# Gate and up projections of a SwiGLU layer: 416 tokens stream past stationary weights, 128 tokens are held stationary while both weights stream past in 512 columns

## The chip, the core and the metric

The kernel runs on one core of one Trainium2 chip. The metric is the device time of one execution in microseconds (us), as the median of several runs. The engines are named as the profile names them: PE (TensorE, matmuls), PEld (TensorE's weight loads), DVE (VectorE), ACT (ScalarE), POOL (GpSimd) and SP (SyncE, which issues the weight DMAs).

## The reference

Two layers of a hybrid decoder work on 544 tokens (512 of a prompt, 32 of samples), model width 1024. The change touches the feed-forward block alone, whose hidden width is 2816:

```python
x = x + rmsnorm(m, g_post_mix)
h = rmsnorm(x, g_pre_ffn)
f = jax.nn.silu(h @ w_gate) * (h @ w_up)
x = x + rmsnorm(f @ w_down, g_post_ffn)
```

## The kernel before

**Layout and precision.** Activations lie transposed in SBUF: features on the 128 partitions, the 544 tokens along the row. Every operand of a projection is split into a rounded high part and a low remainder (`h_hi`, `h_lo`, `w_hi`, `w_lo`, type fp32r), and a product is three matmuls: high by high, high weights by low, low weights by high (lines 491 to 493). ACT makes the high parts and DVE the low ones (`split`, lines 892 and 1132, for weights).

**Tiling.** A unit is 512 rows by 256 columns of a weight (512 KB), loaded into one of four ring slots. `unit_half` multiplies a unit with half of the tokens, 272 columns: four row tiles `k`, two column tiles `ct`, three products, so 24 matmuls, each with a weight load of its own. A pair `j` is 256 hidden columns of gate and of up: four units (gate and up, rows in two parts `kh`), eight unit halves, 192 matmuls. There are eleven pairs in a layer. Gate writes PSUM banks 0 to 3, up banks 4 to 7, two for each half.

**After the matmuls of a pair.** DVE scales gate and up out of PSUM by `r_pre`, the reciprocal root of the pre-norm (`scaled_out`, line 1211; signals `gate_out`, `up_out`), ACT applies silu, DVE multiplies, ACT and DVE split the result into `f_hi` and `f_lo`, which the down projection reads.

**The first pair** stands apart (`normed_units`), because `h` is still being made when it starts. It goes through half 0 of all four units and then half 1 of all four, and waits before each `k` of the first two units of a half for that tile of `h`. The square sums of `h` are matmuls with a matrix of ones (`sum_squares`, line 521). The first half's sum lies in bank 6, which the up projection of half 1 needs; a wait for ACT's root (`pre_root`, line 926) keeps it safe:

```python
if half and i == 2:
    pe.wait_ge(pre_root.sem, pre_root.at(layer, 2 * norm + 1))
kh = i % 2
unit_half(layer, pos + i, 0, range(4 * kh, 4 * kh + 4), from_h, i // 2, half, kh == 0, kh == 1,
          dones[i // 2] if kh else None, h_ready if i < 2 else (lambda k: None))
```

The second half's sum follows the last unit; from it ACT makes the root (line 926), DVE the reciprocal (line 1205) and then the scaled outputs of half 1. Pairs 1 to 10 are a loop on every engine (`ffn_pair`). On PE, half 0 of a pair waits for the outputs of half 0 of the pair before, and half 1 for those of half 1:

```python
def before(half, kh=kh, out=out):
    if kh == 0:
        pe.wait_ge(out.sem, out.at(l, j * 2 + half + 1))
```

Each engine runs its instructions in the written order; semaphores join them. A wait holds everything behind it on its engine.

Of the kernel before, what the change touches and what calls it, by code (L numbers as in the profile page):

```python
# [30 lines left out]
H2 = T // 2  # L31
CH = 128
# [131 lines left out]
def build(nc, x_prompt, x_sample, state_ret, state_conv, w_in, w_out, w_s, b_s, ln_g, ln_b, conv_w,  # L164
# [3 lines left out]
    with ctx:  # L168
# [31 lines left out]
        w_raw = [sb(f"w_raw{s}", [P, 4, 256]) for s in range(RING)]  # L200
        w_hi = [sb(f"w_hi{s}", [P, 4, 256], F32R) for s in range(RING)]
        w_lo = [sb(f"w_lo{s}", [P, 4, 256], F32R, place[f"w_raw{s}"]) for s in range(RING)]
# [3 lines left out]
        f_lo = sb("f_lo", [P, FT, T], F32R)  # L206
        ffn_end = at[0]
# [86 lines left out]
        gate_done, gate_out = signal("gate_done", 11), signal("gate_out", 22)  # L294
        up_done, up_out = signal("up_done", 11), signal("up_out", 22)
        silu_made, f_made = signal("silu_made", 22), signal("f_made", 22)
        f_hi_made, f_lo_made = signal("f_hi_made", 22), signal("f_lo_made", 22)
# [41 lines left out]
        def output_bank(n):  # L339

            return [0, 1, 4, 5, 2, 3, 6, 7][n % 8]

# [32 lines left out]
        def _(sp):  # L375
# [15 lines left out]
            with sp.Fori(0, DEPTH) as l:  # L391
# [5 lines left out]
                with sp.Fori(0, FT // 2) as j:  # L397
                    for i, w in enumerate((w_gate, w_up)):
                        for kh in range(2):
                            load(l, FFN0 + 2 * i + kh, j, part(w, l, 4 * kh, 4, j * 256))  # L400
# [69 lines left out]
        def _(pe):  # L470
# [54 lines left out]
            def normed_units(layer, norm, pos, dones, out, sum_last=lambda: None):  # L525


                for half in range(2):
                    for i in range(4):
# [5 lines left out]
                        if half and i == 2:  # L535
                            pe.wait_ge(pre_root.sem, pre_root.at(layer, 2 * norm + 1))
                        kh = i % 2
                        unit_half(layer, pos + i, 0, range(4 * kh, 4 * kh + 4), from_h, i // 2, half, kh == 0, kh == 1,
                                  dones[i // 2] if kh else None, h_ready if i < 2 else (lambda k: None))
# [27 lines left out]
            with pe.Fori(0, DEPTH) as l:  # L567
# [258 lines left out]
                def ffn_pair(j):  # L826
                    for i, (done, out) in enumerate(((gate_done, gate_out), (up_done, up_out))):
                        for kh in range(2):
                            def before(half, kh=kh, out=out):
                                if kh == 0:  # L830
                                    pe.wait_ge(out.sem, out.at(l, j * 2 + half + 1))
                            unit(l, FFN0 + 2 * i + kh, j, range(4 * kh, 4 * kh + 4), from_h, i,
                                 kh == 0, kh == 1, done if kh else None, before)
                normed_units(l, 1, FFN0, (gate_done, up_done), (up_out.sem, up_out.at(l, 3)),
                             lambda: post_sums(0, 1))
                alone(pe)
                with pe.Fori(1, FT // 2) as j:
                    ffn_pair(j)


                def down_half(n, half, after_two=lambda: None):
# [4 lines left out]
                    if pair == 0 and half == 0:  # L846
                        pe.wait_ge(f_lo_made.sem, f_lo_made.at(l, min(22, k0 + 4)))
                    if pair < 2 and k0 == 0 and half == 0:
                        out = up_out if g else gate_out
                        pe.wait_ge(out.sem, out.at(l, 24))  # L850
# [3 lines left out]
                for n in range(N_DOWN - DOWN_TAIL):  # L854
                    for half in range(2):
                        down_half(n, half)
                for half in range(2):
# [20 lines left out]
        def _(act):  # L878
# [20 lines left out]
            with act.Fori(0, DEPTH) as l:  # L899
# [29 lines left out]
                def post_half(norm, pair, gain, pos, half):  # L929
# [3 lines left out]
                    if pair == 0 and norm and half == 0:  # L933
                        after(f_lo_made, 22)
# [145 lines left out]
                def ffn_pair(j, first):  # L1080
                    if first:
                        pre_root_half(1, 0)
                    else:
                        split(l, FFN0 + 2, j)
                        split(l, FFN0 + 3, j)
                    if first:
                        split(l, FFN0 + 4, j)
                        split(l, FFN0 + 5, j)
                        pre_root_half(1, 1)
                    for half in range(2):  # L1090
                        act.wait_ge(gate_out.sem, gate_out.at(l, j * 2 + half + 1 + 2))
                        act.activation(E[1][:, :, cols(half)], E[0][:, :, cols(half)], ACT.Silu)\  # L1092
                           .then_inc(silu_made.sem, 1)
                    if not first:
                        split(l, FFN0 + 4, j)
                        split(l, FFN0 + 5, j)
                    for half in range(2):
                        act.wait_ge(f_made.sem, f_made.at(l, j * 2 + half + 1))
                        act.activation(f_hi[:, bass.ds(j * 2, 2), cols(half)], acc[:, :, cols(half)], ACT.Copy)\  # L1099
                           .then_inc(f_hi_made.sem, 1)  # L1100
                after(stored, stored.per)
                ffn_pair(0, True)
                with act.Fori(1, FT // 2) as j:
                    ffn_pair(j, False)
# [3 lines left out]
                for n, (pair, k0, nk) in enumerate(DOWN):  # L1108
                    if n + LEAD < N_DOWN:
                        split(l, DOWN0 + n + LEAD, nk=DOWN[n + LEAD][2])  # L1110
                    if k0 + nk == FT:
# [12 lines left out]
        def _(vec):  # L1124
            vec.sem_inc(gate_out.sem, 2)
            vec.sem_inc(up_out.sem, 2)

# [46 lines left out]
            with vec.Fori(0, DEPTH) as l:  # L1174
# [352 lines left out]
                def ffn_pair(j, first):  # L1527
# [78 lines left out]
```

## Time and profile before

| what | value |
|---|---|
| median of 3 runs | 1398.0 us (1395.56 to 1399.4) |
| profiled execution, first to last instruction | 1397.8 us |
| PE busy | 1359.0 us, 97% of the span |
| DVE, ACT busy | 713.3 us (51%), 454.8 us (33%) |
| mean granted TensorE clock | 0.986 of full |
| pairs 1 to 10 of layer 0, the window read | 318.70 to 560.70 us |

The profile is that of one execution; its own time is the span. Matmuls overlap in the pipeline: a row's duration runs from issue to the last result, so the distance between two starts, not the duration, tells what a matmul costs in a stream.

### The profile page before, as it was taken

Reading aid. Unit: us, or ns where it says so; the run is one execution under the profiler, and the core shown is the slowest. Engines: PE = TensorE matmul, PEld = TensorE weight load, DVE = VectorE, ACT = ScalarE, POOL = GpSimd, SP = SyncE. Lnnn points to the kernel's source line nnn. Section 1 sums busy time; section 2 is a strip of 40 time slices with the busy share of each in tenths; the row PEclk is TensorE's granted clock in tenths of the full one; section 3 lists DMA queues with packets and bytes.
Section 4 is the critical chain, followed back from the end, with each engine's and each line's share of the span. In section 5 each row is a group of like instructions: output and inputs, shape, how many; then the busy total and the mean of one; then the engine's idle time right before and its main releaser. Section 6 shows DMA issues by size and latency. Waiting matters only on the chain.

```text
span 1397.8 us, 25646 instructions
## 1 busy us (share of the span) xinstructions
PE 1359.0 (97%) x10681; PEld 1312.8 (94%) x10681; DVE 713.3 (51%) x887; ACT 454.8 (33%) x630; POOL 36.3 (3%) x60
## 2 busy tenths in 40 slices
PE   7999999989999999999979999999999999999997
PEld 6999888989999999999879998899999999999996
DVE  6856658386344444222377465765944444442225
ACT  4532124454222222222254511244522222232222
POOL 3000002000000000000020000020000000000000
PEclk9999998999999999999989999999999999999999
DMA  6323112213332233222343221132222322222221
GB/s 217 91 76 89 49 46 81 91 54 98 90 90 78 87 90 90 83 87 66 110 122 89 76 78 46 46 101 86 64 88 90 90 86 80 89 90 83 91 84 64
DMA packets 110473, 119.09 MB, mean 85 GB/s; under 512 B 4576, under 2 KB 107128, under 8 KB 110136
## 3 DMA queue, kind: packets, MB, share of 16 engines
q1 hardware_dynamic: 107456, 108.57, 25.6%
q0 software_dynamic: 2496, 8.27, 2.0%
q8 instruction: 60, 0.98, 0.3%
q10 hardware_dynamic: 440, 1.09, 0.2%
q14 instruction: 21, 0.17, 0.0%
HBM read 113.23 MB, written 4.69 MB: 84 GB/s over the span
## 4 chain that ended last, share of the span: by engine, by line
PE 89%; DVE 5%; ACT 3%; issue 2%; DMA 0%; ACTq 0%; DVEq 0%
PE ps L491 27%; PE ps L493 27%; PE ps L492 26%; PE ps L660 1%; DVE x L1168 1%; PE ps L663 1%; ACT h_hi L911 1%; DVE r_post L1152 1%; PE ps L703 1%; PE ps L678 1%; PE ps L521 1%; DVE y L1163 1%; PE ps L641 1%; DVE r_pre L1205 1%; PE ps L719 1%
## 5 line engine op out<-in xcount | busy, mean ns | idle before, releaser
L491 PE MATMUL ps<-h_hi,w_hi 128*128 128x272 f32 x2240 | 661.7, 295 | 21.3 <-DVE h_lo L1189 11.2
L493 PE MATMUL ps<-h_lo,w_hi 128*128 128x272 f32 x2240 | 649.3, 290 | 0.0
L492 PE MATMUL ps<-h_hi,w_lo 128*128 128x272 f32 x2240 | 647.1, 289 | 0.0
L491 PEld LDWEIGHTS ps<-h_hi,w_hi 128*128 128x128 f32 x2240 | 425.1, 190 | 32.0 <-ACT h_hi L911 22.6
L492 PEld LDWEIGHTS ps<-h_hi,w_lo 128*128 128x128 f32 x2240 | 427.3, 191 | 2.9 <-issue 2.5
L493 PEld LDWEIGHTS ps<-h_lo,w_hi 128*128 128x128 f32 x2240 | 424.3, 189 | 0.0
L1132 DVE TENSOR_TENSOR w_lo<-w_raw,w_hi 128x1024 fp32r<-128x1024 f32 (+1 forms) x208 | 244.9, 1182 | 276.2 <-ACT w_hi L892 274.2
L892 ACT ACTIVATE w_hi<-w_raw 128x1024 fp32r<-128x1024 f32 (+1 forms) x208 | 211.7, 1021 | 234.8 <-DMA w_raw<-in_w_down 146.0
L491 PE MATMUL ps<-f_hi,w_hi 128*128 128x272 f32 x704 | 204.2, 290 | 0.0
L493 PE MATMUL ps<-f_lo,w_hi 128*128 128x272 f32 x704 | 203.1, 289 | 0.0
L492 PE MATMUL ps<-f_hi,w_lo 128*128 128x272 f32 x704 | 202.4, 288 | 0.0
L492 PEld LDWEIGHTS ps<-f_hi,w_lo 128*128 128x128 f32 x704 | 133.2, 189 | 0.1
L491 PEld LDWEIGHTS ps<-f_hi,w_hi 128*128 128x128 f32 x704 | 132.5, 188 | 0.1
L493 PEld LDWEIGHTS ps<-f_lo,w_hi 128*128 128x128 f32 x704 | 132.3, 188 | 0.0
L1211 DVE TENSOR_TENSOR evac<-ps,r_pre 128x544 f32<-128x544 f32 x88 | 63.0, 722 | 126.2 <-PE ps L493 125.6
L1099 ACT ACTIVATE f_hi<-acc 128x544 f32 (+1 forms) x44 | 29.0, 659 | 163.3 <-DVE acc L1548 163.3
L1211 DVE TENSOR_TENSOR acc<-ps,r_pre 128x544 f32<-128x544 f32 x44 | 31.8, 723 | 88.0 <-PE ps L493 88.0
L1092 ACT ACTIVATE evac<-evac 128x544 f32<-128x544 f32 x44 | 29.0, 659 | 142.1 <-DVE evac L1211 142.1
L1220 DVE TENSOR_TENSOR acc<-acc,evac 128x544 f32<-128x544 f32 x24 | 17.4, 724 | 55.6 <-ACT evac L938 55.4
L967 ACT ACTIVATE acc<-evac 32x1088 f32<-32x1088 f32 x32 | 35.5, 1111 | 27.3 <-DVE evac L1211 23.7
L911 ACT ACTIVATE h_hi<-x,prm 128x272 fp32r<-128x272 f32 x64 | 29.8, 514 | 38.1 <-DVE x L1168 37.1
L1299 DVE RECIPROCAL rn<-rn 128x512 f32<-128x512 f32 (+1 forms) x10 | 28.7, 2872 | 18.5 <-ACT rn L1006 18.5
(177 smaller groups left out, 1141.2 us busy)
## 6 DMA issues: line engine op xcount, KB each, us to landing
w_raw<-in_w_in SPq DMA_DIRECT2D x52, 512.0 KB, 3.7
w_raw<-in_w_gate SPq DMA_DIRECT2D x44, 512.0 KB, 3.7
w_raw<-in_w_up SPq DMA_DIRECT2D x44, 512.0 KB, 3.7
w_raw<-in_w_down SPq DMA_DIRECT2D x36, 512.0 KB, 3.4
w_raw<-in_w_out SPq DMA_DIRECT2D x16, 512.0 KB, 3.4
w_raw<-in_w_down SPq DMA_DIRECT2D x16, 256.0 KB, 2.9
tab<-in_table POOLq DMA_DIRECT2D x2, 1536.0 KB, 6.4
st_s<-in_state_ret POOLq DMA_DIRECT2D x8, 256.0 KB, 4.7
```

The source lines that it names most:

```text
L491: pe.matmul(out, wh, hi[:, cols(half)], start=begins, stop=False)
L492: pe.matmul(out, wl, hi[:, cols(half)], start=False, stop=False)
L493: mm = pe.matmul(out, wh, lo[:, cols(half)], start=False, stop=ends)
L892: act.activation(w_hi[s][:, 0:nk, :], w_raw[s][:, 0:nk, :], ACT.Copy).then_inc(w_hi_made[s], 1)
L911: act.activation(h_hi[:, k, cols(half)], x[:, k, cols(half)], ACT.Copy, scale=prm[:, gain + k:gain + k + 1]).then_inc(h_hi_made.sem, 1)
L967: ins = act.activation(acc[to:to + 32], E[pair % 2][32 * qd_:32 * qd_ + 32], ACT.Copy)
L1092: act.activation(E[1][:, :, cols(half)], E[0][:, :, cols(half)], ACT.Silu)\
L1099: act.activation(f_hi[:, bass.ds(j * 2, 2), cols(half)], acc[:, :, cols(half)], ACT.Copy)\
L1132: vec.tensor_tensor(w_lo[s][:, 0:nk, :], w_raw[s][:, 0:nk, :], w_hi[s][:, 0:nk, :], ALU.subtract)\
L1211: vec.tensor_tensor(dst[:, :, cols(half)], bank_pair(group, half), over(r_pre[:, :, cols(half)], [P, 2, H2]), ALU.mult).then_inc(out.sem, 1)
L1220: vec.tensor_tensor(acc[:, :, cols(half)], acc[:, :, cols(half)], E[0][:, :, cols(half)], ALU.add).then_inc(post_acc.sem, 1)
L1299: then(vec.reciprocal(r, r))
```

## The change

The first pair of a layer keeps its matmuls, but the four units come as gate `kh` 0, up `kh` 0, gate `kh` 1, up `kh` 1, in the loads too. In pairs 1 to 10 the tokens are divided 416 (`TM`) and 128. For the 416 the weights are stationary as before, in one piece of 416 columns instead of two of 272. For the last 128 tokens `h` is the stationary operand and the weights are the moving one: 256 columns of gate and 256 of up side by side, 512 columns into bank 2, with the tokens on the partitions. ACT and DVE make silu and product there (`g_tok`, `f_tok`, with the norm's root as a value per partition, `r_tok`), and PE turns the 128 by 256 result back with two transposes into bank 7, one pair later. Gate has banks 0 and 1, up banks 4 and 5, without a second set, and a pair waits for `gate_out` and `up_out` of the whole pair before it. Pair 1 is written out; the loop runs from 2.

```diff
-                        if half and i == 2:
+                        kh, group = (i // 2, i % 2) if norm else (i % 2, i // 2)
+                        if half and group and kh == 0:
                             pe.wait_ge(pre_root.sem, pre_root.at(layer, 2 * norm + 1))
...
+                def by_weights(pos, kh, bank, ct):
+                    s = pos % RING
+                    out = ps[:, bank + ct, 0:TM]
+                    for i in range(4):
+                        k = 4 * kh + i
+                        wh, wl = (ring[:, s, i, P * ct:P * ct + P] for ring in (ring_hi, ring_lo))
+                        pe.matmul(out, wh, h_hi[:, k, 0:TM], start=(k == 0), stop=False)
+                        pe.matmul(out, wl, h_hi[:, k, 0:TM], start=False, stop=False)
+                        mm = pe.matmul(out, wh, h_lo[:, k, 0:TM], start=False, stop=(k == KT - 1))
+                    return mm
+
+                def by_tokens(pos, kh):
+                    s = pos % RING
+                    out = ps[:, TOK_BANK, :].rearrange("p (g c) -> p g c", g=2)
+                    for i in range(4):
+                        k = 4 * kh + i
+                        wh, wl = (ring[:, s:s + 2, i, :] for ring in (ring_hi, ring_lo))
+                        pe.matmul(out, h_hi[:, k, TM:T], wh, start=(k == 0), stop=False)
+                        pe.matmul(out, h_lo[:, k, TM:T], wh, start=False, stop=False)
+                        mm = pe.matmul(out, h_hi[:, k, TM:T], wl, start=False, stop=(k == KT - 1))
+                    return mm
+
+                def turn_f(n):
+                    pe.wait_ge(f_tok_made.sem, f_tok_made.at(l, n))
+                    for i in range(2):
+                        tr = transpose(ps[:, TURN_BANK, P * i:P * i + P], f_tok[:, P * i:P * i + P], ident)
+                    tr.then_inc(f_turned.sem, 1)
+
+                def ffn_pair(j, first=False):
+                    for kh in range(2):
+                        gate, up = FFN0 + 2 * kh, FFN0 + 2 * kh + 1
+                        landed_unit(gate, j)
+                        if kh == 0:
+                            pe.wait_ge(gate_out.sem, gate_out.at(l, j + 1))
+                        by_weights(gate, kh, 0, 0)
+                        mm = by_weights(gate, kh, 0, 1)
+                        if kh:
+                            mm.then_inc(gate_done.sem, 1)
+                        elif not first:
+                            turn_f(j - 1)
+                        landed_unit(up, j)
+                        if kh == 0:
+                            pe.wait_ge(up_out.sem, up_out.at(l, j + 1))
+                        by_weights(up, kh, 4, 0)
+                        if kh == 0 and not first:
+                            pe.wait_ge(f_tok_made.sem, f_tok_made.at(l, j - 1))
+                        by_tokens(gate, kh).then_inc(w_used[gate % RING], 1)
+                        by_weights(up, kh, 4, 1).then_inc(w_used[up % RING], 1)
...
+                def ffn_pair(j, first=False):
+                    split(l, FFN0 + 2, j)
+                    split(l, FFN0 + 3, j)
+                    if not first:
+                        round_turned(j - 1)
+                    split(l, FFN0 + 4, j)
+                    silu(slice(0, TM), j + 2)
+                    split(l, FFN0 + 5, j)
                     if first:
...
+                        after(r_tok_made, 1)
+                    s = (FFN0 + 2) % RING
+                    act.wait_ge(w_used[s], USES[s] * l + (FFN0 + 2) // RING + j + 2)
+                    act.activation(g_tok[:], ps[:, TOK_BANK, 0:256], ACT.Silu, scale=r_tok[:, 0:1])\
+                       .then_inc(g_tok_made.sem, 1)
+                    round_f(j, slice(0, TM), j + 2)
```

The last `ffn_pair` is ACT's; DVE's has the same parts in the same order (split, split, low part of the turned tile, split, `tokens_out` of gate, split, `f_tok`, `tokens_out` of up, multiply, low part of `f`).

Three places on PE show what moves. In the rows, `w_hi2` is slot 2 of the ring (before, each slot has its own name; after, the ring is one tensor), and a row's bracket names the semaphores that it waits for. First, the second half of the first pair, before, where the eight tiles of `h` have been waited for when the wait for the root comes; L533 is the wait's line:

```order
L533 REGISTER_ALU
L491 MATMUL ps<-h_hi_62,w_hi3_72 128x272 [waits h_lo_made,h_hi_made]
L492 MATMUL ps<-h_hi_62,w_lo3_76 128x272
L493 MATMUL ps<-h_lo_63,w_hi3_72 128x272
L491 MATMUL ps<-h_hi_62,w_hi3_72 128x272
L492 MATMUL ps<-h_hi_62,w_lo3_76 128x272
L493 MATMUL ps<-h_lo_63,w_hi3_72 128x272
L491 MATMUL ps<-h_hi_62,w_hi0_69 128x272 [waits pre_root]
```

The same place after the change (the four lines of `unit_half` are now 505 to 507 and 547); the tile waited for in these rows is the fourth, not the eighth:

```order
L547 REGISTER_ALU
L505 MATMUL ps<-h_hi_62,w_hi_66 128x272 [waits h_lo_made,h_hi_made]
L506 MATMUL ps<-h_hi_62,w_lo_67 128x272
L507 MATMUL ps<-h_lo_63,w_hi_66 128x272
L505 MATMUL ps<-h_hi_62,w_hi_66 128x272
L506 MATMUL ps<-h_hi_62,w_lo_67 128x272
L507 MATMUL ps<-h_lo_63,w_hi_66 128x272
L505 MATMUL ps<-h_hi_62,w_hi_66 128x272 [waits pre_root]
```

So the wait for `pre_root` has moved from behind two units to behind one. Second, the boundary between the first pair and pair 1, before; L521 is the square sum of the second half, and the wait for `gate_out` here is for half 0 only (half 1's stands 24 matmuls later):

```order
L519 REGISTER_ALU [waits up_out]
L521 MATMUL ps<-acc_59,ones_56 128x272 [waits pre_acc]
L521 MATMUL ps<-acc_59,ones_56 128x272
L837 UNCONDITIONAL_BRANCH
L837 ISA
L480 ISA [waits gate_out]
L491 MATMUL ps<-h_hi_62,w_hi2_71 128x272 [waits w_lo_made2,w_hi_made2]
```

The same boundary after the change, where L535 is the square sum and L852 the first of the 416-column products:

```order
L533 REGISTER_ALU [waits up_out]
L535 MATMUL ps<-acc_59,ones_56 128x272 [waits pre_acc]
L535 MATMUL ps<-acc_59,ones_56 128x272
L879 REGISTER_ALU [waits w_lo_made2,w_hi_made2]
L852 MATMUL ps<-h_hi_62,w_hi_66 128x416 [waits gate_out]
L853 MATMUL ps<-h_hi_62,w_lo_67 128x416
```

The wait for `gate_out` now asks for its second count, which is the first pair's half 1, right behind the sum from which that half is scaled. Third, the middle of a pair in the loop after the change, between the gate unit and the up unit; it has no counterpart before, where one unit follows the other:

```order
L854 MATMUL ps<-h_lo_63,w_hi_66 128x416
L869 ISA
L871 MATMUL ps<-cst_49,f_tok_71 128x128 [waits f_tok_made]
L871 MATMUL ps<-cst_49,f_tok_71 128x128
L852 MATMUL ps<-h_hi_62,w_hi_66 128x416 [waits up_out,w_lo_made3,w_hi_made3]
```

The two transposes are added there, with the wait for the pair before's `f_tok`.

## Rows read from the trace of the kernel before

**Rows 1.** The profile's page: span, PE's busy time, and the chain by engine.

```profile
span 1397.8 us, 25646 instructions
PE 1359.0 (97%) x10681; PEld 1312.8 (94%) x10681; DVE 713.3 (51%) x887; ACT 454.8 (33%) x630; POOL 36.3 (3%) x60
PE 89%; DVE 5%; ACT 3%; issue 2%; DMA 0%; ACTq 0%; DVEq 0%
```

**Rows 2.** Windows: us, busy (count) of PE, PEld, DVE, ACT, POOL, granted clock.

```profile
318.70:560.70 242.00, 241.80 (x1922) 241.57 (x1921) 109.11 (x123) 70.15 (x85) 0.00 (x0) 1.00 0.30 87
...
18.35:24.40 6.05, 6.05 (x27) 6.05 (x28) 5.24 (x9) 6.05 (x11) 5.65 (x9) 0.50 0.89 323
...
1389.90:1393.10 3.20, 3.16 (x14) 2.52 (x15) 2.71 (x4) 1.49 (x3) 0.00 (x0) 0.50 0.17 65
```

**Rows 3.** Timeline of PE at low clock: start, duration.

```profile
19.84 0.43 PE L491 MATMUL ps<-h_hi,w_hi 128*128 128x272 f32 x1
...
20.52 0.43 PE L491 MATMUL ps<-h_hi,w_hi 128*128 128x272 f32 x1
```

**Rows 4.** Timeline of PE at the end of the first pair, layer 0.

```profile
317.72 1.08 PE L521 MATMUL ps<-acc,ones 128*128 128x272 f32 x4
318.44 0.49 PE L491 MATMUL ps<-h_hi,w_hi 128*128 128x272 f32 x1
318.77 0.29 PE L492 MATMUL ps<-h_hi,w_lo 128*128 128x272 f32 x1
```

**Rows 5.** Timeline of PEld behind transposes.

```profile
70.50 0.19 PEld L491 LDWEIGHTS ps<-h_hi,w_hi 128*128 128x128 f32 x1
70.61 0.19 PEld L492 LDWEIGHTS ps<-h_hi,w_lo 128*128 128x128 f32 x1
70.74 0.19 PEld L493 LDWEIGHTS ps<-h_lo,w_hi 128*128 128x128 f32 x1
```

**Rows 6.** Timeline of PE around ten transposes between projection matmuls.

```profile
69.39 0.29 PE L493 MATMUL ps<-h_lo,w_hi 128*128 128x272 f32 x1
69.52 0.60 PE L603 MATMUL ps<-cst,kT 128*128 128x128 f32 x4
...
70.73 0.28 PE L492 MATMUL ps<-h_hi,w_lo 128*128 128x272 f32 x1
```

**Rows 7.** Timeline of PE, first pair, second half of layer 0.

```profile
308.00 0.36 PE L491 MATMUL ps<-h_hi,w_hi 128*128 128x272 f32 x1 [0.40 <-DVE h_lo L1189]
...
310.15 0.36 PE L491 MATMUL ps<-h_hi,w_hi 128*128 128x272 f32 x1 [0.41 <-DVE h_lo L1189]
```

**Rows 8.** Timeline of ACT, the same stretch.

```profile
308.94 0.94 ACT L911 ACTIVATE h_hi<-x,prm 128x272 fp32r<-128x272 f32 x2 [0.66 <-DVE x L1168]
...
310.33 0.47 ACT L926 ACTIVATE r_pre<-ps,eps 128x272 f32<-128x272 f32 x1
...
316.06 1.06 ACT L892 ACTIVATE w_hi<-w_raw 128x1024 fp32r<-128x1024 f32 x1 [3.26 <-DMA w_raw<-in_w_gate]
318.84 0.49 ACT L926 ACTIVATE r_pre<-ps,eps 128x272 f32<-128x272 f32 x1 [1.72 <-PE ps L521]
```

**Rows 9.** Timeline of DVE, the same stretch.

```profile
305.20 0.92 DVE L1189 SCALAR_TENSOR_TENSOR h_lo<-x,prm,h_hi 128x272 fp32r<-128x272 f32 x2
...
317.15 1.22 DVE L1132 TENSOR_TENSOR w_lo<-w_raw,w_hi 128x1024 fp32r<-128x1024 f32 x1 [0.21 <-ACT w_hi L892]
319.36 1.85 DVE L1205 RECIPROCAL r_pre<-r_pre 128x272 f32<-128x272 f32 x1 [0.98 <-ACT r_pre L926]
321.25 0.72 DVE L1211 TENSOR_TENSOR evac<-ps,r_pre 128x544 f32<-128x544 f32 x1
```

**Rows 10.** Timeline of PE: first work behind idle stretches, in brackets.

```profile
18.35 0.56 PE L491 MATMUL ps<-h_hi,w_hi 128*128 128x272 f32 x1 [3.59 <-DVE h_lo L1189]
...
696.62 1.19 PE L521 MATMUL ps<-acc,ones 128*128 128x272 f32 x4 [1.55 <-DVE acc L1220]
...
1389.94 1.33 PE L873 MATMUL ps<-cst,x 128*128 128x128 f32 x5 [3.20 <-DVE x L1168]
```

More of the change, by code:

```diff
@@ L206, in build @@
         f_lo = sb("f_lo", [P, FT, T], F32R)
+        g_tok = sb("g_tok", [P, 256])
+        f_tok = sb("f_tok", [P, 256])
+        r_diag = sb("r_diag", [P, P])
+        r_tok = sb("r_tok", [P, 1])
         ffn_end = at[0]
@@ L397, in _ @@
                 with sp.Fori(0, FT // 2) as j:
-                    for i, w in enumerate((w_gate, w_up)):
-                        for kh in range(2):
-                            load(l, FFN0 + 2 * i + kh, j, part(w, l, 4 * kh, 4, j * 256))
+                    for kh in range(2):
+                        for i, w in enumerate((w_gate, w_up)):
+                            load(l, FFN0 + 2 * kh + i, j, part(w, l, 4 * kh, 4, j * 256))
                 for n, (c, k0, nk) in enumerate(DOWN):
@@ L823, in _ @@
                                   after_two=(lambda: post_sums(0, 0)) if half and kh == 0 else (lambda: None))
[L826 to L833, printed above, removed]
@@ L835, in _ @@
+                normed_units(l, 1, FFN0, (gate_done, up_done), (up_out.sem, up_out.at(l, 1)),
                              lambda: post_sums(0, 1))
                 alone(pe)
-                with pe.Fori(1, FT // 2) as j:
+                ffn_pair(1, True)
+                with pe.Fori(2, FT // 2) as j:
                     ffn_pair(j)
@@ L1077, in _, with silu @@
                 pre_ffn(1, range(4))
-                def ffn_pair(j, first):
-                    if first:
[L1082 to L1100, printed above, removed]
+                def silu(part, n):
+                    act.wait_ge(gate_out.sem, gate_out.at(l, n))
+                    act.activation(E[1][:, :, part], E[0][:, :, part], ACT.Silu).then_inc(silu_made.sem, 1)
@@ new lines, in first_pair @@
+                def first_pair():
+                    pre_root_half(1, 0)
+                    split(l, FFN0 + 4, 0)
+                    split(l, FFN0 + 5, 0)
+                    pre_root_half(1, 1)
+                    for half in range(2):
+                        silu(cols(half), half + 1)
+                    for half in range(2):
+                        round_f(0, cols(half), half + 1)
+                def ffn_pair(j, first=False):
[6 more added lines that the diff above has]
+                    split(l, FFN0 + 5, j)
+                    if first:
+                        after(r_tok_made, 1)
[4 more added lines that the diff above has]
+                    round_f(j, slice(0, TM), j + 2)
@@ new lines, in tokens_out, with ffn_pair @@
+                def tokens_out(dst, bank, out):
+                    vec.tensor_tensor(dst[:, :, 0:TM], ps[:, bank:bank + 2, 0:TM], over(r_pre[:, :, 0:TM], [P, 2, TM]),
+                                      ALU.mult).then_inc(out.sem, 1)
+                def ffn_pair(j, first=False):
+                    split(l, FFN0 + 2, j)
+                    split(l, FFN0 + 3, j)
+                    if not first:
+                        low_turned(j - 1)
+                    split(l, FFN0 + 4, j)
+                    vec.wait_ge(gate_done.sem, gate_done.at(l, j + 1))
+                    tokens_out(E[0], 0, gate_out)
+                    split(l, FFN0 + 5, j)
+                    if first:
+                        after(r_tok_made, 1)
+                    vec.wait_ge(g_tok_made.sem, g_tok_made.at(l, j))
+                    vec.scalar_tensor_tensor(f_tok[:], ps[:, TOK_BANK, 256:512], r_tok[:, 0:1], g_tok[:],
+                                             ALU.mult, ALU.mult).then_inc(f_tok_made.sem, 1)
+                    s = (FFN0 + 3) % RING
+                    vec.wait_ge(w_used[s], USES[s] * l + (FFN0 + 3) // RING + j + 2)
+                    tokens_out(acc, 4, up_out)
+                    multiply(slice(0, TM), j + 2)
+                    low_f(j, slice(0, TM), j + 2)
```

135 lines of the change are left out of this document (85 added, 50 removed).

## The prediction, before the run

> **What bounds the kernel.** I read the page first: PE is busy for 97% of the span and makes 89% of the chain that ended last [rows 1]. So a change in DVE or ACT work counts only where PE comes to wait for it, and a change in PE's own stream counts in full. Next the windows: in the loop of pairs 1 to 10 of layer 0, PE issues 1922 matmuls in 242.00 us at full clock and is never idle, which is 242.00 / 1922 = 125.9 ns for a matmul of 272 columns [rows 2]. What is in those 125.9 ns decides the case. The reader should look at the same matmul at the low clock: three of them take 20.52 - 19.84 = 0.68 us, 226.7 ns each [rows 3], which is 272 columns at 1.2 GHz exactly. At 2.4 GHz 272 columns are 113.3 ns, so at full clock each matmul carries 12.6 ns that are not one column per clock.
>
> **What the change does to the stream.** A pair has 192 matmuls of 272 columns now, 52224 columns. After it has 96 of 416 and 24 of 512, again 52224 columns, in 72 matmuls fewer. The columns save nothing; only what a matmul costs beside its columns can. No row shows a matmul of 416 or 512 columns in this precision, so I bound it. Lower end: the extra time is something that a longer matmul hides. The fp32 sums go over 272 columns in passes; four records take from 317.72 until one spacing before 318.77, that is 0.92 us or 230 ns [rows 4], 3.3 above twice 113.3. With 3.3 ns, 416 columns cost 176.6 ns and 512 cost 216.6. Upper end: the extra time goes with the columns, 125.9 / 272 = 0.463 ns per column, so 192.5 and 237.0 ns. Between them: 12.6 ns for every matmul, 185.9 and 225.9 ns. I take the middle one. The low clock shows no extra at all, and twelve nanoseconds that vanish when the columns come half as fast look like a start-up that the pass before can cover, rather than a rate; I have no row that separates these, so both ends stay in the range. Then
>
> - before, 192 x 125.9 = 24.17 us a pair;
> - after, 96 x 185.9 + 24 x 225.9 = 17.85 + 5.42 = 23.27 us;
> - two transposes: ten of them stretch the way from one L493 to the L492 behind the next L491 to 70.73 - 69.39 = 1.34 us; less two spacings that is 0.109 us each [rows 6], so 0.22 us.
>
> That is 23.49 us, 0.68 less. Ten pairs in each of two layers: **-13.6 us**. At the lower end it is 22.15 + 0.22 = 22.37, or -36.0 us; at the upper 24.17 + 0.22, or +4.4 us.
>
> **What stays hidden in the loop.** PE would be busy without a break for 23.5 us a pair. The ring slots come free at about 9.6, 11.9, 21.3 and 23.5 us, and each is wanted again 13.9 us later or more; refilling took from 311.7 (when the unit that freed the slot ended: 310.15 and twelve spacings [rows 7]) to ACT's start at 316.06, 4.4 us, then 1.06 and 1.22 us [rows 8, 9], 6.7 in all. Gate's last matmul lies 7.2 us before the end of the pair, and scaling 832 instead of 544 columns is some 0.72 x 832 / 544 = 1.1 us [rows 9], so the single set of gate banks is free in time. Up's last matmul ends the pair, its 1.1 us follow, and PE wants those banks 4.7 us into the next pair: cover about 3 us. `f_tok` needs two short operations, under 0.7 us each by the 0.72 for more columns, and has 6.7 us until the transposes. If DVE fell 3 us behind, every microsecond more would count twenty times; DVE is busy 109 of 242 us there [rows 2], so I cost all of this at nothing.
>
> **The first pair.** Here the change takes cover away, twice in each layer. First, half 1. PE now goes over eight tiles of `h` before it asks for the root; it waits 0.40 and 0.41 us for late tiles [rows 7]. After, it asks after four tiles. Those are there at 305.20 + 0.92 = 306.12 [rows 9], and their matmuls are done by about 307.3. But ACT comes to the root only behind all eight tiles and the last square, and ends it at 310.33 + 0.47 = 310.80 [rows 8]. PE stands still for 3.5 us. From 310.9 it has three units, 72 x 125.9 = 9.06 us, and the sum, 0.92: pair 1 could begin at 320.9, where it begins at 318.77 - 0.13 = 318.64 now [rows 4]: +2.3 us. The earlier half 0 can't give this back, since ACT's order is unchanged.
>
> Second, the boundary. The sum of half 1 is followed by ACT's root, DVE's reciprocal and the scaled gate, from 317.72 + 1.08 = 318.80 [rows 4] to 321.25 + 0.72 = 321.97 [rows 9]: 3.2 us. Now 24 matmuls of pair 1 run on the banks of half 0 meanwhile; after, PE's first matmul of pair 1 waits for that gate. The split queued ahead of the reciprocal on DVE comes later too (its slot is freed by the second unit, at 313.9 instead of 311.7, so it ends near 320.6 against 318.4 [rows 9]), but the reciprocal can't start before 321.5, so it hides. Pair 1 begins at 320.9 + 0.16 + 3.2 = 324.3. The start of the loop is 5.7 us late in each layer: **+11.3 us**.
>
> **The clock.** Both waits leave PE idle for 3.3 to 3.5 us. After 3.59 us idle the profile shows the low clock for 6.05 us of work, after 3.20 us for 3.20 us; after 1.55 us the four sums took 1.19 us, the full clock's time but for a slow first load [rows 2, 4, 10]. A microsecond of work at low clock loses 1 - 125.9 / 226.7 = 0.44 us, so such a stretch costs 1.4 to 2.7 us, 2.05 in the middle. There are four new idle stretches; that all four are answered isn't certain, since the length lies between two that were. I take three: **+6.2 us**, bounds 0 and 10.8.
>
> **Sum.** 1397.8 - 13.6 + 11.3 + 6.2 = 1401.7 us. The profiled time lies 0.2 us under the median of the runs, so no correction. With the clock's bounds this case runs from 1395.5 to 1406.3.
>
> **Rivals.** *The extra time goes with the columns.* Then nothing is saved and the transposes, the waits and the clock remain: +4.4 + 11.3 + 6.2, 1419.7 us. For it speaks that a stream held at 272 / 125.9 = 2.16 columns per nanosecond would look just as these rows do at full clock; against it, that the stream has no such extra at low clock [rows 3], where such a limit would only have to be out of reach. It decides as soon as a matmul of 416 columns takes 190 ns.
>
> *The extra time is the weight load's, and long matmuls hide it* (the other side: faster). The load is recorded at 190 ns, longer than the spacing, and two loads follow each other at 0.11 us when nothing streams, while the next takes 0.13 under a stream [rows 5]; 113 ns of columns are hardly more than 110 of load. With 173 ns of columns a load would vanish, as it does in the sums [rows 4]. Then -36.0 + 11.3 + 6.2 = -18.5, 1379.3 us. Against it: the load of 110 ns is already shorter than the 113.3 that it should hide behind. It decides if 416 columns take under 180 ns. The Trainium skill (TensorE: Matmul & The Clock Gate, section Back-to-back issue gap) speaks for this case: it gives N / 2.4 + 2.5 ns for a matmul in a warm stream, 175.8 and 215.8 ns here, and by it the loop would save about 38 us. For 272 columns the same rule gives 115.8, and this trace has 125.9, so the rule does not describe this stream as it stands.
>
> *The waits of the first pair are not there* is no case of its own: the order of the rows and ACT's times fix them; without them the sum would be 1384.
>
> **Chances and range.** Likeliest case 0.61, of which 0.05 below, 0.32 within and 0.24 above 0.3% (4.2 us, about what a measurement of this kernel tells from no change), since 1401.7 lies near that border and the clock's part is the loosest. Columns 0.24, all slower. Hidden load 0.15, all faster. So faster 0.20, same 0.32, slower 0.48. The range 1385 to 1420 leaves out the hidden load and a little above; the likeliest case's own is 1395 to 1407.
>
> **What would show it.** Starts of the 416-column matmuls 186 ns apart and of the 512-column ones 226 (177 and 217, or 193 and 237, name the rival); 23.5 us from pair to pair, with no idle PE in the loop. PE idle about 3.5 us ahead of the first pair's second unit of half 1, released by ACT's root, and 3.3 us ahead of pair 1, released by DVE's scaled gate; a low granted clock behind some of the four. The forecast is wrong if the matmul's price is at either end, if the loop waits for `up_out` or `f_tok`, or if the clock stays up through all four stretches.

## The result and the profile after

The median after is 1409.05 us (1407.54 to 1409.97, 4 runs) beside 1398.45 us before, measured together with it (1395.56 to 1399.4, 4 runs): ratio 1.0087, 95% interval 1.0074 to 1.0101. The change makes the kernel slower by 10.6 us. The page of the profiled execution, its span, two of its engine lines and the chain:

```profile
span 1408.1 us, 22714 instructions
PE 1358.7 (96%) x9281; PEld 1286.6 (91%) x9281; DVE 694.4 (49%) x851; ACT 450.7 (32%) x630; POOL 36.3 (3%) x60
...
PE 88%; DVE 5%; ACT 3%; issue 2%; DMA 1%; ACTq 0%; DVEq 0%; SPq 0%
```

Beside [rows 1]: 1400 matmuls fewer, PE busy for the same time (1358.7 and 1359.0 us), and a span 10.3 us longer. The chain's rows look as before, so shares alone say nothing here; the stages do. I cut both traces at the starts of the last `w_out` matmul, of pair 1's first matmul, and of the first and last matmul of the down projection, and add the two layers. For pair 1 the cut lies one spacing ahead of its second matmul, as the prediction did with 318.64, because the first one's own start is recorded too early behind the sums (318.44) and ahead of a slow first load behind a wait (326.08):

| stage | before, us | after, us | difference |
|---|---|---|---|
| last `w_out` matmul to pair 1 (first pair) | 64.1 | 78.8 | +14.7 |
| pairs 1 to 10 | 484.1 | 480.2 | -3.9 |
| down projection | 268.2 | 268.6 | +0.4 |
| the rest | 581.4 | 580.5 | -0.9 |

PE's waits, in total, times, and the longest:

```profile
PE ps L505 <- ACT r_pre L993: 7.3, 4, 3.3
...
PE ps L852 <- DVE evac L1297: 6.6, 2, 3.3
```

Each has a wait of 3.3 us in each layer: the first pair waits for ACT's root, and pair 1 for the gate that DVE scales. (The first row also counts two short waits for the root elsewhere.) The timeline of PE around them in both layers, with the start, the duration and in brackets the idle time ahead:

```profile
311.11 0.59 PE L505 MATMUL ps<-h_hi,w_hi 128*128 128x272 f32 x1 [3.25 <-ACT r_pre L993]
...
321.69 1.08 PE L535 MATMUL ps<-acc,ones 128*128 128x272 f32 x4
326.08 0.46 PE L852 MATMUL ps<-h_hi,w_hi 128*128 128x416 f32 x1 [3.31 <-DVE evac L1297]
...
332.99 0.40 PE L863 MATMUL ps<-w_hi,h_hi 128*128 128x512 f32 x1
335.56 0.39 PE L865 MATMUL ps<-w_lo,h_hi 128*128 128x512 f32 x1
335.79 0.35 PE L852 MATMUL ps<-h_hi,w_hi 128*128 128x416 f32 x1
344.69 0.35 PE L854 MATMUL ps<-h_lo,w_hi 128*128 128x416 f32 x1
...
1000.43 0.56 PE L505 MATMUL ps<-h_hi,w_hi 128*128 128x272 f32 x1 [3.25 <-ACT r_pre L993]
...
1015.46 0.71 PE L852 MATMUL ps<-h_hi,w_hi 128*128 128x416 f32 x1 [3.31 <-DVE evac L1297]
1016.67 0.55 PE L852 MATMUL ps<-h_hi,w_hi 128*128 128x416 f32 x1
1017.71 0.55 PE L852 MATMUL ps<-h_hi,w_hi 128*128 128x416 f32 x1
```

The first and the last start of an unbroken run give the price of a matmul. For 416 columns it is (344.69 - 335.79) / 47 = 189.4 ns, and for 512 (335.56 - 332.99) / 11 = 233.6 ns. Over all spacings of two matmuls of one length between 340 and 540 and between 1035 and 1230 us, the means are 189.6 ns (1526 spacings) and 232.3 ns (372). At the low clock three matmuls of 416 columns take 1017.71 - 1016.67 = 1.04 us, 346.7 ns each, which is 416 / 1.2 as it was 272 / 1.2 in [rows 3].

The chain behind the two waits, on ACT and DVE, answers to [rows 8, 9]:

```profile
310.59 0.47 ACT L993 ACTIVATE r_pre<-ps,eps 128x272 f32<-128x272 f32 x1
```

```profile
321.26 1.23 DVE L1218 TENSOR_TENSOR w_lo<-w_raw,w_hi 128x1024 fp32r<-128x1024 f32 x1 [4.06 <-ACT w_hi L959]
323.33 1.85 DVE L1291 RECIPROCAL r_pre<-r_pre 128x272 f32<-128x272 f32 x1 [0.84 <-ACT r_pre L993]
325.30 0.72 DVE L1297 TENSOR_TENSOR evac<-ps,r_pre 128x544 f32<-128x544 f32 x1
```

The root ends at 310.59 + 0.47 = 311.06, and PE starts at 311.11. The scaled gate ends at 326.02, and PE starts at 326.08. The split ahead of the reciprocal is over by 322.49, and DVE then waits 0.84 us for the root: the split is hidden here.

The windows, read as [rows 2]:

```profile
326.10:565.00 238.90, 238.90 (x1218) 226.04 (x1219) 96.67 (x103) 65.19 (x81) 0.00 (x0) 1.00 0.27 84
311.10:314.30 3.20, 3.19 (x14) 3.19 (x15) 3.13 (x4) 1.06 (x1) 0.00 (x0) 0.50 0.02 6
1000.50:1003.80 3.30, 3.30 (x15) 3.30 (x16) 3.23 (x4) 1.06 (x1) 0.00 (x0) 0.50 0.01 2
1015.50:1020.90 5.40, 5.40 (x16) 5.15 (x17) 5.29 (x9) 3.78 (x5) 0.00 (x0) 0.50 0.00 0
326.10:330.00 3.90, 3.90 (x21) 3.86 (x22) 3.79 (x8) 3.10 (x5) 0.00 (x0) 1.00 0.00 0
```

Pairs 1 to 10 of layer 0 run without idle time at full clock: 23.89 us a pair, where it was 24.20. Three of the four idle stretches are followed by the low clock; the one ahead of pair 1 in layer 0 is not (last row).

### The profile page after: what moved, and what is told of

It reads as the page before. It is cut to its first block, busy times and chain, and to the rows that moved or that the text cites. A ratio compares the mean times of both kernels' runs of the same rounds, so it can differ in the third digit from the quotient of the medians.

```text
span 1408.1 us, 22714 instructions
## 1 busy us (share of the span) xinstructions
PE 1358.7 (96%) x9281; PEld 1286.6 (91%) x9281; DVE 694.4 (49%) x851; ACT 450.7 (32%) x630; POOL 36.3 (3%) x60
## 4 chain that ended last, share of the span: by engine, by line
PE 88%; DVE 5%; ACT 3%; issue 2%; DMA 1%; ACTq 0%; DVEq 0%; SPq 0%
PE ps L505 15%; PE ps L507 15%; PE ps L506 15%; PE ps L852 9%; PE ps L853 9%; PE ps L854 9%; PE ps L865 3%; PE ps L864 3%; PE ps L863 3%; PE ps L675 1%; DVE x L1254 1%; PE ps L678 1%; ACT h_hi L978 1%; DVE r_post L1238 1%; PE ps L718 1%
## 5 line engine op out<-in xcount | busy, mean ns | idle before, releaser
L505 PE MATMUL ps<-h_hi,w_hi 128*128 128x272 f32 x960 | 291.5, 304 | 23.0 <-DVE h_lo L1275 7.9
L507 PE MATMUL ps<-h_lo,w_hi 128*128 128x272 f32 x960 | 280.9, 293 | 0.0
L506 PE MATMUL ps<-h_hi,w_lo 128*128 128x272 f32 x960 | 280.2, 292 | 0.0
L852 PE MATMUL ps<-h_hi,w_hi 128*128 128x416 f32 x640 | 228.1, 356 | 6.6 <-DVE evac L1297 6.6
L853 PE MATMUL ps<-h_hi,w_lo 128*128 128x416 f32 x640 | 225.2, 352 | 0.0
L854 PE MATMUL ps<-h_lo,w_hi 128*128 128x416 f32 x640 | 224.7, 351 | 0.0
L505 PEld LDWEIGHTS ps<-h_hi,w_hi 128*128 128x128 f32 x960 | 185.4, 193 | 32.5 <-ACT h_hi L978 17.0
L506 PEld LDWEIGHTS ps<-h_hi,w_lo 128*128 128x128 f32 x960 | 186.1, 194 | 2.8 <-issue 2.5
L507 PEld LDWEIGHTS ps<-h_lo,w_hi 128*128 128x128 f32 x960 | 184.9, 193 | 0.0
L852 PEld LDWEIGHTS ps<-h_hi,w_hi 128*128 128x128 f32 x640 | 120.7, 189 | 10.1 <-DVE evac L1297 7.5
L853 PEld LDWEIGHTS ps<-h_hi,w_lo 128*128 128x128 f32 x640 | 121.2, 189 | 2.6
L854 PEld LDWEIGHTS ps<-h_lo,w_hi 128*128 128x128 f32 x640 | 120.8, 189 | 1.7
L865 PE MATMUL ps<-w_lo,h_hi 128*128 128x512 f32 x160 | 63.2, 395 | 0.0
```

Source lines behind the costliest of these rows:

```text
L505: pe.matmul(out, wh, hi[:, cols(half)], start=begins, stop=False)
L506: pe.matmul(out, wl, hi[:, cols(half)], start=False, stop=False)
L507: mm = pe.matmul(out, wh, lo[:, cols(half)], start=False, stop=ends)
L852: pe.matmul(out, wh, h_hi[:, k, 0:TM], start=(k == 0), stop=False)
L853: pe.matmul(out, wl, h_hi[:, k, 0:TM], start=False, stop=False)
L854: mm = pe.matmul(out, wh, h_lo[:, k, 0:TM], start=False, stop=(k == KT - 1))
```

## The experiments

Two questions were open. Are the waits what the first pair costs? And why does the stream save so little? **Main theory:** the order of units and banks makes the waits, and what a matmul costs beyond one column a clock goes mostly with its columns, because fp32r columns come at a limited pace. **Rivals:** a wait that is taken away comes back elsewhere; the extra is a fixed start-up; the extra is the weight load's. Runs without an interval are single executions; from these only a matmul's price is read, as the distance of two starts in the trace. All diffs are against the changed kernel.

**x1_boundary: pair 1 waits only for the banks that it needs.** Its gate goes to banks 0 and 1, where the first pair's gate of half 0 was. DVE frees those of up's half 0 and then bank 2 (gate of half 1, now the tokens' bank) in this order, so `gate_out`'s second count, ahead of pair 1's up, covers both.

```diff
-                            pe.wait_ge(gate_out.sem, gate_out.at(l, j + 1))
+                            pe.wait_ge(gate_out.sem, gate_out.at(l, 1 if first else j + 1))
...
-                            pe.wait_ge(up_out.sem, up_out.at(l, j + 1))
+                            out, n = (gate_out, 2) if first else (up_out, j + 1)
+                            pe.wait_ge(out.sem, out.at(l, n))
```

> The changed kernel, but pair 1's first gate unit waits for the first pair's half 0 alone (banks 0 and 1), and the up unit behind it waits for half 1 of gate. Theory (the wait at the boundary is a cost of its own): PE's 3.31 us of idle time ahead of pair 1 go in both layers, because 24 matmuls of 416 columns (4.5 us) now run over ACT's root, DVE's reciprocal and the scaling (3.2 us); with them goes the one stretch of low clock that followed (2.5 us). That is 6.6 to 9.1 us less than the changed kernel, 1400 to 1402.5 us. Rival (the wait only moves to the up unit or to the weights of pair 1): the idle time turns up again a few us into pair 1 and the time stays at 1407 to 1409 us.

Measured: 1400.09 us (10 runs; before 1396.73, 23 runs), ratio 1.0021 (1.0008 to 1.0034). The first pair falls from 39.3 and 39.5 us to 35.8 in both layers (cut as above). In PE's waits from 280 to 340 us the root is left, and none for the scaled gate:

```profile
PE ps L505 <- ACT r_pre L994: 3.3, 1, 3.3
```

So the boundary cost some 3.6 us a layer, and 2.4 us of low clock behind it in layer 1; it was not needed and did not come back.

**x2_units: the first pair in the old order** (gate in full, then up), with the loads in the new one.

```diff
-                        kh, group = (i // 2, i % 2) if norm else (i % 2, i // 2)
+                        kh, group = i % 2, i // 2
...
-                        unit_half(layer, pos + i, 0, range(4 * kh, 4 * kh + 4), from_h, group, half, kh == 0, kh == 1,
+                        unit_half(layer, pos + (2 * kh + group if norm else i), 0, range(4 * kh, 4 * kh + 4), from_h,
+                                  group, half, kh == 0, kh == 1,
...
```

> The changed kernel, but the first pair goes through its units in the order of the kernel before (gate, gate, up, up), loads unchanged. Theory (the wait for the root vanishes, but the slot of the up unit comes free 3 us later and its split stands ahead of the reciprocal on ACT and DVE): the 3.25 us of idle time ahead of the second unit go, the first pair ends about 2.3 us earlier, and the idle time ahead of pair 1 grows from 3.3 to about 5; net 1.5 to 2 us a layer and some low clock, 1403 to 1406 us. Rival (nothing is queued on that split): the whole 2.3 us a layer and the low clock of 1.4 us behind it, about 1401.5 us.

Measured: 1412.18 us (4 runs; before 1396.73, 23 runs), ratio 1.0099 (1.007 to 1.0127): no faster than the change itself (1.0087), so both the theory and its rival failed. PE's waits from 280 to 340 us, and DVE's timeline at the first of them:

```profile
PE ps L853 <- DVE evac L1298: 5.1, 1, 5.1
PE ps L505 <- ACT h_hi L979: 2.8, 1, 2.8
```

```profile
290.76 0.92 DVE L1276 SCALAR_TENSOR_TENSOR h_lo<-x,prm,h_hi 128x272 fp32r<-128x272 f32 x2
...
292.23 1.22 DVE L1219 TENSOR_TENSOR w_lo<-w_raw,w_hi 128x1024 fp32r<-128x1024 f32 x1
```

The wait for the root is gone. But the second unit of half 0 is now gate's `kh` 1, third in the order of loads, and PE stands for 2.8 us. The view names ACT, whose tiles 6 and 7 end then too; the tiles that PE wants next, 4 and 5, were ready at 291.68, and the low part of the weights, for which PE waits ahead of these tiles, ends at 293.45, so it is that; PE starts 0.37 us behind it. The boundary wait grows from 3.3 to 5.1 us. The low clock follows these waits in both layers. A wait that was taken away came back elsewhere, as the first of the rivals above has it, and at a place that I had overlooked.

**x3_both: x1 and x2 together,** and the split of `FFN0 + 5` moved behind the root on ACT, and behind reciprocal and scaled gate on DVE:

```diff
+                    pre_root_half(1, 1)
                     split(l, FFN0 + 5, 0)
-                    pre_root_half(1, 1)
...
-                    split(l, FFN0 + 5)
                     recip_pre(1, 1)
                     scaled_out(E[0], 0, 1, gate_out, gate_done, 1, FFN0 + 2)
+                    split(l, FFN0 + 5)
```

> Both edits of the two runs before, and the split of the late slot moved behind root, reciprocal and scaled gate on ACT and DVE. Theory (all that the change costs beside the stream is these two waits and the clock behind them): 5.8 us a layer and 5.2 us of low clock less than the changed kernel, 1391 to 1394 us, 4 to 7 us faster than the kernel before, because the stream of pairs 1 to 10 is 3.0 us a layer shorter there. Rival (the moved split is late for pair 1's first up unit, or the first half waits for weights): 1 to 2 us a layer come back, 1394 to 1398 us, no change from the kernel before.

Measured: 1395.32 us (12 runs; before 1396.73, 23 runs), ratio 0.9984 (0.997 to 0.9998): in the rival's range, since the first half waits for weights, and hardly told from the kernel before. Of the long waits from 280 to 340 us only that for the weights in half 0 stays, and the low clock with it. PE's waits, and the window behind:

```profile
PE ps L505 <- ACT h_hi L980: 2.8, 1, 2.8
```

```profile
293.60:296.80 3.20, 3.20 (x16) 3.20 (x16) 2.94 (x4) 0.00 (x0) 0.00 (x0) 0.50 0.02 5
```

**x7_mixed: as x3_both, but with the old order in half 1 alone.** Half 0 goes in the order in which the weights come; half 1, with all weights there, goes through gate first and asks for the root two units later.

```diff
-                        kh, group = (i // 2, i % 2) if norm else (i % 2, i // 2)
+                        kh, group = (i // 2, i % 2) if norm and not half else (i % 2, i // 2)
...
```

> The run with both edits showed a wait of 2.8 us for the weights of the second gate unit in the first half of the first pair, with low clock behind it. Here the first half of the first pair takes the changed kernel's order of units (gate, up, gate, up) and the second half that of the kernel before (gate, gate, up, up); the boundary's wait and the moved split are as in that run. Theory (what was left of the cost were this wait and the clock): the first pair takes 32.0 to 32.8 us instead of 33.7, the loop 239.1 to 239.4, no low clock between 230 and 690 us; with 134.2 for the down projection that is 2.2 to 2.9 us a layer under the kernel before, a ratio of 0.996 to 0.997. Rival (the second half waits for a slot or a split of pair 1, now freed in another order): an idle stretch of 1 us or more shows at the start of pair 1 and the ratio stays at 0.998.

Measured: 1391.42 us (5 runs, 1389.53 to 1391.99) beside 1396.34 before (9 runs), ratio 0.9959 (0.9944 to 0.9975): 0.4% faster than the kernel before, and so faster than the change. The first pair takes 32.1 us in both layers, as before (32.1), and pairs 1 to 10 take 239.2 us (before: 242.0), all cut as above. The waits from 280 to 340 us are short ones for tiles of `h`, and the clock is full from 230 to 690 us:

```profile
PE ps L505 <- DVE h_lo L1277: 2.7, 5, 0.9
```

```profile
230.00:690.00 460.00, 455.79 (x2902) 438.82 (x2902) 192.35 (x216) 142.65 (x202) 5.97 (x8) 1.00 0.27 86
```

**x4_short: a part of the columns in pieces half as long.** Of the four 416-column products of a gate unit and an up unit one is cut into two of 208 columns (the second goes to bank 3), and every 512-column product is cut into two of 256. A pair has 168 matmuls and loads instead of 120.

```diff
+                    parts = ((bank + ct, slice(0, TM)),)
+                    if bank == 0 and ct == 0:
+                        parts = ((0, slice(0, TM // 2)), (3, slice(TM // 2, TM)))
...
+                    for g in range(2):
+                        out = ps[:, TOK_BANK + 4 * g, 256 * g:256 * g + 256]
...
```

> The changed kernel with one of the four 416-column products of a unit pair cut into two of 208 columns, and the 512-column products cut into 256 and 256; the results are the same. Theory (columns: 5.8 ns a matmul and 0.441 ns a column, through the three lengths measured): 208 columns cost 98 ns and 256 cost 119, and a pair takes 24.2 us instead of 23.95. Rival (weight loads set a floor, at 110 ns as two loads follow each other or at the 125.9 ns of 272 columns): 208 and 256 columns both cost 110 to 126 ns, the two lengths about alike, and a pair takes 24.8 to 25.7 us. A fixed 12.6 ns (the prediction's step) would give 99 and 119 and isn't told from the first theory here; it is told by 416 and 512.

Measured: 1428.22 us (one run). PE's timeline, first and last of 24 matmuls each:

```profile
400.92 0.26 PE L856 MATMUL ps<-h_hi,w_hi 128*128 128x208 f32 x1
403.47 0.27 PE L858 MATMUL ps<-h_lo,w_hi 128*128 128x208 f32 x1
...
408.37 0.28 PE L868 MATMUL ps<-w_hi,h_hi 128*128 128x256 f32 x1
411.11 0.28 PE L870 MATMUL ps<-w_lo,h_hi 128*128 128x256 f32 x1
```

That is 110.9 ns for 208 columns and 119.1 for 256, and a pair takes 24.9 us (the loop of layer 1, 249.4 us), in the rival's range. A line through 125.9 at 272 and 189.4 at 416 columns has 0.441 ns a column and 6.0 ns beside them; it gives 97.7, 118.8 and, for 512, 231.7. So 256 and 512 lie on it and 208 does not: there the matmul takes as long as two loads lie apart when nothing streams, 0.11 us [rows 5]. By the line the two meet near 240 columns, an estimate; that the load is the floor below it is read from this one length. A fixed 12.6 ns gives 119.3 at 256 columns, so this length tells nothing between the two laws.

**x5_long: 512 tokens as columns and 32 stationary tokens.** Every matmul of pairs 1 to 10 has 512 columns; a quarter of the load's columns in those by tokens.

```diff
-TM = T - 128
+NT = 32
+TM = T - NT
```

> The changed kernel divided 512 and 32 instead of 416 and 128: 512 columns of h in one piece past a 128-column weight load, and 512 columns of weights in two strided pieces past a load of only 32 columns; the results are the same. Theory (the columns themselves stream at 0.44 ns each at full clock, whatever is loaded beside them): both kinds cost 232 ns, a pair 27.9 us, the loop of a layer 279 us instead of 239, some 1487 us in all. Rival (the weight load of 128 columns running beside a matmul slows its stream): the kind with the 32-column load falls towards 216 ns, and the loop to 275 us. A third outcome (the two strided pieces were what made 512 columns cost 232): the kind in one piece costs 226 ns or less.

Measured: 1494.66 us (one run). PE's timeline, first and last of 48 by weights (load of 128 columns) and of 12 by tokens (load of 32):

```profile
395.30 0.39 PE L853 MATMUL ps<-h_hi,w_hi 128*128 128x512 f32 x1
406.21 0.40 PE L855 MATMUL ps<-h_lo,w_hi 128*128 128x512 f32 x1
406.44 0.39 PE L864 MATMUL ps<-w_hi,h_hi 128*32 128x512 f32 x1
408.96 0.40 PE L866 MATMUL ps<-w_lo,h_hi 128*32 128x512 f32 x1
```

10.91 / 47 = 232.1 ns and 2.52 / 11 = 229.1 ns. Both stay on the line's 231.7 within some 3 ns, where a fixed 12.6 ns gives 225.9. A load a quarter as wide takes off at most 3 of the 19 ns beyond 213.3: most of the extra is not the load's. Nor is it the two pieces', since 512 columns cost as much in one piece (232.1) as in two (232.3 in the changed kernel). The loop of layer 1 took 281.7 us, where 279 was expected; the two transposes take 0.33 us a pair here.

**x6_two_byte: two bytes instead of four.** The moving tensors are read as bf16, as many elements side by side, and the stationary one is a bf16 tile of zeros: gate and up of pairs 1 to 10 come out as zero.

```diff
+                def two_byte(buf):
+                    return buf[:].bitcast(mybir.dt.bfloat16)
...
+                        hi, lo = (two_byte(h)[:, k, 0:TM] for h in (h_hi, h_lo))
+                        pe.matmul(out, zero[:], hi, start=(k == 0), stop=False)
```

> The changed kernel with the loop's products on two-byte operands: the moving operand is the same number of columns read as 2-byte elements of the same tiles, in one piece, the stationary one a tile of zeros in bf16, so gate and up of pairs 1 to 10 come out as zero. Instructions, columns and waits are the same. Theory (the extra per column at full clock comes from reading 4-byte columns at 2.4 GHz): 416 columns cost 173.3 + 2 to 4 = 175 to 178 ns and 512 cost 215 to 218, the loop 223 us a layer instead of 239, 1374 to 1378 us in all. Rival (it lies in PE or in the accumulation, whatever the operands' width): 189 and 232 ns and 1405 to 1409 us.

Measured: 1380.59 us (one run; before 1396.34). First and last of 48 on PE:

```profile
404.35 0.34 PE L856 MATMUL ps<-h_hi,zero 128*128 128x416 bf16 x1
412.61 0.34 PE L858 MATMUL ps<-h_lo,zero 128*128 128x416 bf16 x1
```

175.7 ns, 2.4 beyond 416 / 2.4; for 512 columns 215.5 ns (12 starts, 401.76 to 404.13). These are the theory's prices; the time is 2.6 us above its range. A start-up of 12.6 ns for every matmul is not there. But the stationary operand has two bytes here too, and its load is recorded at 98 ns, not at 188 as in x8, so this run alone does not say which of the two operands matters.

**x8_zero and x9_spread: which part of it.** The first is the control: fp32r zeros as the stationary operand, the moving one as in the changed kernel. The second reads two-byte elements that lie four bytes apart, so that a matmul passes over the same stretch of SBUF as with fp32r; its stationary zeros are bf16. In both, gate and up of pairs 1 to 10 are zero.

```diff
+        zero = sb("zero", [P, P], F32R)
```

```diff
+                        hi, lo = (two_byte(h)[:, k, 1:2 * TM:2] for h in (h_hi, h_lo))
```

> A control for the two-byte run: the stationary operand of the loop's products is a tile of zeros again, but in fp32r, and the moving operands are the changed kernel's own 4-byte ones, so gate and up of pairs 1 to 10 come out as zero. Theory (the 4-byte operands cost the extra, not the data): 189 and 232 ns, 239 us a loop, 1405 to 1409 us. Rival (zeros stream faster, or one stationary tile read again and again does): 176 and 216 ns and 225 us a loop.

> The two-byte run with the moving elements 4 bytes apart (the upper half of each 4-byte element), so that a matmul reads 2-byte elements over the same stretch of SBUF as the changed kernel does; the stationary tile is the bf16 zeros, so gate and up of pairs 1 to 10 come out as zero. Theory A (what counts is the stretch of SBUF that is passed over at 2.4 columns a nanosecond): 189 and 232 ns, with the same jitter. Theory B (what counts is the bytes handed over or the 4-byte format): 176 and 216 ns, without jitter, 225 us a loop and 1377 to 1381 us.

Measured: 1407.73 and 1397.25 us (one run each; before 1399.5). First and last of 48 on PE, of the control and then of the spread elements:

```profile
407.38 0.35 PE L853 MATMUL ps<-h_hi,zero 128*128 128x416 f32 x1
416.21 0.35 PE L855 MATMUL ps<-h_lo,zero 128*128 128x416 f32 x1
```

```profile
405.24 0.34 PE L856 MATMUL ps<-h_hi,zero 128*128 128x416 bf16 x1
413.84 0.34 PE L858 MATMUL ps<-h_lo,zero 128*128 128x416 bf16 x1
```

187.9 ns in the control, so zeros in themselves change little (189.4 in the changed kernel), and 183.0 with spread elements, between the prices of theory A and theory B. Of the 187.9 - 175.7 = 12.2 ns between four and two bytes, 7.3 come with the longer stretch alone. Whether the other 4.9 are the format's or the four-byte load's stays open, since both differ between these two runs. Over all spacings of 512 columns in the same windows as above, the control has 228.4 ns, the spread elements 225.8 and the two-byte ones side by side 215.9: there some 10 of the 12.5 ns come with the stretch, and zeros take off some 4 (232.3 in the changed kernel).

## Why the prediction was half right

The prediction was 1401.7 us with a range of 1385 to 1420; the time, 1409.05, lies in the range and 7.3 us above the forecast. A range of 35 us holds most of the way from one of the stream's bounds to the other, so that the time lies in it says little of the stream. The sum by terms, for both layers:

| term | forecast | measured | from |
|---|---|---|---|
| stream of pairs 1 to 10 | -13.6 | -6.3 | stage -3.9, less 2.4 of low clock in layer 1 |
| waits of the first pair | +11.3 | +11.9 | stage +14.7, less low clock of twice 1.4 |
| low clock | +6.2 | +5.2 | 2.4 + twice 1.4 |
| other stages | 0 | -0.5 | +0.4 - 0.9 |

Here 2.4 us is what the loop of layer 1 takes longer than that of layer 0 (241.3 and 238.9 us), and 1.4 us is 14 matmuls by 226.7 - 125.9 ns. The terms give +10.3 where +3.9 was forecast, 6.4 of the 7.3 us; the other 0.9 lie between the span after, 1408.1, and the median of the runs.

**The stream: the mis-sized term, and the cause of the miss.** The step that failed is "12.6 ns for every matmul", which I took between the two bounds. Measured, what a matmul has beyond one column a clock is 12.6 ns at 272 columns, 16.1 at 416 and 20.3 at 512 (19.0 by the mean of all spacings): by the line of x4, 6.0 ns for the matmul and 0.024 for each column. So 72 matmuls fewer in a pair save 0.4 us, and the two transposes take 0.2 back. The loop's own 23.89 us a pair is 0.31 less than before, 0.1 better than this sum; prices from one run of matmuls resolve no more. The reason that I gave, that an extra which vanishes at the low clock looks like a start-up, was the wrong reading of [rows 3]: a pace of 1 / 0.441 = 2.27 columns a nanosecond is out of reach at 1.2 columns a nanosecond, as the sentence on the first rival had it. What the extra comes from is shown in part: the load's width has at most 3 ns of it (x5), with two-byte operands side by side nearly all of it goes (x6), and most of the difference comes back when the moving elements lie as far apart as fp32r ones (x8 and x9). The rest, 4.9 ns at 416 columns, has no cause shown. Neither rival holds as it stood: the price of 416 columns, 189.4 ns, lies halfway between the forecast's 185.9 and the columns' 192.5, and the hidden load's 176.6 is about what two-byte operands reach. The Trainium skill (TensorE: Matmul & The Clock Gate, section Back-to-back issue gap) gives N / 2.4 + 2.5 ns at full clock, which it calls the gap of a single matmul, where the prediction took it for that of a stream; for these lengths it makes an estimate of 175.8 and 215.8 ns. The two-byte stream of x6 agrees with 175.7 and 215.5, and the fp32r stream with its 189.4 and 233.6 does not.

**What stays hidden in the loop** stayed so: PE busy 238.90 of 238.90 us, with no wait for `up_out`, `f_tok` or a split.

**The waits of the first pair** came where the order of the rows had them, by the engines named and at the size: 3.25 us for ACT's root (3.5 forecast) and 3.31 us for DVE's scaled gate (3.3). Together they start the loop 5.9 us later in each layer (5.7). That they are the cost is shown by taking them away: x1 removes the second, x3 both, and x7 both without a new one.

**The clock** fell behind three of the four idle stretches, as taken, each time for its own length: 3.2 to 3.3 us of work twice, and 5.4 us once. That it was three is luck: x4 and x5, with the same four waits, also show three, but x6, x8 and x9 show four. The forecast had no row to tell these apart.

So the change holds a gain of 6.3 us and a loss of 17.1, and only the gain belongs to the new tiling. The loss belongs to the order of the first pair and to one wait that asked for more than it needed; x7, without this loss, is 4.9 us faster than the kernel before.

## What to carry to other kernels

Before a stream is cut into longer matmuls, measure one spacing at two lengths in the kernel's own operand type: one length can't tell a fixed cost from a cost per column, and here that choice was worth 7.3 us. When buffers are renamed, a wait has to be written anew for the buffers that it now guards: with the count that the pairs of the loop need, pair 1's wait held PE 3.3 us a layer for banks that pair 1 wants only later. In this kernel the order of the units had to follow the order in which the weights arrive while they arrived, and could change where all were there (x3 against x7).

## What was not expected of the hardware

- fp32r operands pass TensorE more slowly than two-byte ones at full clock: 189.4 against 175.7 ns for 416 columns; at the low clock the fp32r matmul takes 346.7 ns, a column a clock.
- Two-byte elements four bytes apart lose part of that too (183.0 against 175.7 ns), so the stretch of SBUF that is passed over counts, not the bytes used alone.
- A matmul of 208 columns with its own load takes 110.9 ns, the distance of two loads.
- The same idle time of 3.31 us was followed by the low clock in layer 1 and not in layer 0, and one of 2.79 us was followed by it in x3. Counted over the changed kernel, x4, x5, x6, x8 and x9, the low clock came behind 9 of 12 idle stretches of 3.31 us and behind all 12 of 3.25 us. The length of the idle stretch alone does not decide; what else does was not tried.
